# Expert weights in a ring of four 32 KB places instead of nine 16 KB slots, and the full-width item moved to the third pair

### Which function is being tuned?

```python
def moe_swiglu(x, w_router, b_router, wg, wu, wd):
    logits = (x @ w_router).astype(jnp.float32) + b_router.astype(jnp.float32)
    top_v, top_i = lax.top_k(logits, TOP_K)
    top_w = jax.nn.softmax(top_v, axis=-1)
    combine = jnp.sum(jax.nn.one_hot(top_i, N_EXPERTS, dtype=jnp.float32) * top_w[..., None], axis=-2)
    combine = combine.astype(x.dtype)
    out = jnp.zeros_like(x)
    for e in range(N_EXPERTS):
        out = out + combine[..., e:e + 1] * swiglu(x, wg[e], wu[e], wd[e])
    return out
```

### Which lines change?

The ring has four places of 32 KB a partition. A group of two successive units of one stream, kind and block is brought by one transfer and lands with one semaphore; a place is loaded again when both its units are used. The last d unit of the second block has a transfer of its own. The host lays the weights out so that a partition's row of a group is contiguous (32 KB; 24 KB for g and u in the second block). The first four groups (A g 0-1, A g 2-3, A u 0-1, A u 2-3) go to places 0, 3, 1 and 2, and wait for these events of the front:

```diff
             def ring_free(s):
 
-                if s in (0, 1, 2):
-                    sp.wait_ge(lo_ready, MOE_UNIT0 - 5 + 2 * s)
-                elif s == 7:
-                    sp.wait_ge(unit_done, MOE_UNIT0 - 4)
-                elif s in (4, 6):
+                if s == 0:
+                    sp.wait_ge(lo_ready, MOE_UNIT0 - 3)
+                elif s == 3:
                     sp.wait_ge(unit_done, MOE_UNIT0 - 1)
                 else:
                     sp.wait_ge(unit_done, MOE_UNIT0)
...
-            for n in LOADS:
+            for g in LOADS:
+                n = g[0]
                 p, b, stream, kind, q = UNITS[n]
...
-                if n in FIRST_SLOT:
+                if n in FIRST_PLACE:
                     ring_free(SLOT[n])
                 else:
                     sp.wait_ge(unit_done, done(BEFORE[n]))
-                fetch(SLOT[n], kind, b, expert_source(kind, b, q, experts[p, stream]), landing(n))
-
+                fetch(places[SLOT[n]][:, 0:len(g) * width_of(kind, b)], group_source(kind, b, q // 2, experts[p, stream]), landing(n))
```

```diff
+def groups():
+
+    out = {}
+    for n, (p, b, stream, kind, q) in enumerate(UNITS):
+        out.setdefault((p, b, stream, kind, q // 2), []).append(n)
+    return list(out.values())
...
+def place_groups():
+
+    slot, use, before, offset, times = {}, {}, {}, {}, [0] * RING
+    holds = {}
+    for g in LOADS:
+        s = FIRST_PLACE[g[0]] if g[0] in FIRST_PLACE else min(holds, key=lambda r: holds[r])
+        before[g[0]] = holds.get(s)
+        for at, n in enumerate(g):
+            slot[n], use[n], offset[n] = s, times[s], at
         times[s] += 1
-        holds[s] = n
...
+        holds[s] = g[-1]
```

The sizes, and the order of the items (the capacity of 128 stands third among the wide ones):

```diff
-ITEM_CAP = [96, NARROW, FULL, NARROW, 96, NARROW, 96, NARROW]
-ITEM_RANK = [0, 4, 1, 5, 2, 6, 3, 7]
-SECOND = (0, 4)
+ITEM_CAP = [96, NARROW, 96, NARROW, FULL, NARROW, 96, NARROW]
+ITEM_RANK = [0, 4, 2, 5, 1, 6, 3, 7]
+SECOND = (0, 2)
...
-RING = 9
...
+RING = 4
+PLACE = 2 * EUNIT
...
-HIGH_PLACES = 2
-SPLIT_AHEAD = 3
...
+PARTS = 4
+PART = EUNIT // PARTS
+SPLIT_AHEAD = 1
```

```diff
             def products_split(n, b, kind, q):
 
                 o = SPLIT_ORDINAL[n]
-                for part in range(2):
+                for part in range(PARTS):
                     pe.wait_ge(lo_ready, part_count(o, part))
...
+                    if part < PARTS - 1:
+                        last.then_inc(part_done, 1)
                 last.then_inc(unit_done, 1)
...
                 for _ in range(n):
-                    mm(psum, parts[:, 0:P], parts[:, 0:HALF], start=True, stop=True)
-
-            unread(3, bank[1])
+                    mm(psum[:, 0:T], ident, cst[:, 0:T], start=True, stop=True)
+
+            unread(2, bank[1])
             turn(3, 1)
-            unread(3, bank[1])
+            unread(2, bank[1])
```

More of the change, by code:

```diff
@@ L162, with first_groups @@
 GATHER_B_FIRST = 2
-RING = 9
[L168 to L173, removed]
+RING = 4
+PLACE = 2 * EUNIT
+EXTRA_RING = 2 * RING
+def groups():
[3 more added lines that the diff above has]
+    return list(out.values())
+def first_groups(kind):
+    return [[AT[0, 0, "A", kind, q], AT[0, 0, "A", kind, q + 1]] for q in (0, 2)]
+FIRST_PLACE = {g[0]: s for g, s in zip(first_groups("g") + first_groups("u"), (0, 3, 1, 2))}
+LOADS = sorted(groups(), key=lambda g: (g[0] not in FIRST_PLACE, g[0]))
 def raw_place(n):
@@ L182 @@
 SPLIT_ORDINAL = {n: o for o, n in enumerate(SPLIT_AT)}
-HIGH_PLACES = 2
-SPLIT_AHEAD = 3
-def place_units():
-    slot, use, before, times = {}, {}, {}, [0] * RING
-    holds, high = {}, {}
-    for n in LOADS:
[L192 to L198, removed]
-        times[s] += 1
-        holds[s] = n
[L201 to L208, removed]
+PARTS = 4
[9 more added lines that the diff above has]
+            slot[n], use[n], offset[n] = s, times[s], at
+        times[s] += 1
+        holds[s] = g[-1]
+        assert before[g[0]] is None or before[g[0]] < g[0]
+    return slot, use, before, offset
+SLOT, USE, BEFORE, OFFSET = place_groups()
 C_ID, C_TRI, C_ONES = 0, 128, 256
@@ L448, in build @@
         fetched = [sem(f"fetched{n}") for n in range(RING)]
+        extra_in = [sem(f"extra_in{n}") for n in range(EXTRA_RING)]
         x_in = [[sem(f"x_in{t}_{n}") for n in range(2)] for t in range(TT)]
@@ L539, in raw_of, with group_source, extra_source, unit_place @@
         def raw_of(n):
-            c0 = raw_place(n) % 2 * UNIT
-            return ring[raw_place(n) // 2][:, c0:c0 + UNIT]
+            c0 = raw_place(n) % 4 * UNIT
+            return places[raw_place(n) // 4][:, c0:c0 + UNIT]
         def banks_of(n, count, width):
             return psum[:, n:n + count, 0:width]
-        def expert_source(kind, b, q, e):
-            return wd_exp[e, sum(DOWN_UNITS[:b]) + q] if kind == "d" else (wgu_0, wgu_1)[b][e, "gu".index(kind), q]
+        def group_source(kind, b, q, e):
+            if kind == "d":
+                return wd_1b[e] if (b, q) == (1, 1) else wd_0[e, 2 * b + q]
+            return (wgu_0, wgu_1)[b][e, "gu".index(kind), q]
+        def extra_source(kind, b, q, e):
+            c0 = q % 2 * width_of(kind, b)
+            return group_source(kind, b, q // 2, e)[:, c0:c0 + width_of(kind, b)]
+        def unit_place(n):
+            p, b, stream, kind, q = UNITS[n]
+            return slice(OFFSET[n] * width_of(kind, b), (OFFSET[n] + 1) * width_of(kind, b))
+        def weights(n):
+            return places[SLOT[n]][:, unit_place(n)]
+        def extra_place(u):
+            return places[u % EXTRA_RING // 2][:, u % 2 * EUNIT:(u % 2 + 1) * EUNIT]
         def parts_of(n, width):
```

111 lines of the change are left out of this document (55 added, 56 removed).

### Where does the old version spend its time?

The page is one execution under the profiler, slowest core; times in us unless marked ns, Lnnn a source line. Parts: engine busy times, 40 slices in busy tenths (PEclk is TensorE's granted clock), DMA queues, the critical chain, the costliest instruction groups (busy, mean ns, idle before and its releaser), DMA issues.

```text
span 1242.9 us, 20424 instructions
## 1 busy us (share of the span) xinstructions
PE 1210.8 (97%) x9111; PEld 739.0 (59%) x9111; DVE 449.2 (36%) x622; ACT 335.1 (27%) x386; POOL 90.3 (7%) x108
## 2 busy tenths in 40 slices
PE   8999999999999999999999999999999999999996
PEld 7987888887988534444556667633343443353452
DVE  5988654548895401000554644500100010000013
ACT  5666343444462000000443544400000000010001
POOL 0761000000570000000000000000000000000000
PEclk9999999999998999999999999999999999999999
DMA  9746555553356899999989999999999999999993
GB/s 371 282 168 245 176 199 186 187 181 144 117 205 269 347 386 426 420 426 427 428 357 429 426 406 412 428 426 427 428 424 423 428 426 427 427 428 424 425 426 143
DMA packets 38841, 426.58 MB, mean 343 GB/s; under 512 B 4320, under 2 KB 4448, under 8 KB 7392
## 3 DMA queue, kind: packets, MB, share of 16 engines
q1 hardware_dynamic: 37440, 421.06, 82.4%
q0 software_dynamic: 1024, 3.67, 0.9%
q10 hardware_dynamic: 288, 0.52, 0.1%
HBM read 424.19 MB, written 1.05 MB: 342 GB/s over the span
## 4 chain that ended last, share of the span: by engine, by line
PE 81%; DMA 8%; DVE 5%; ACT 2%; issue 2%; POOL 1%; SPq 0%; DVEq 0%; POOLq 0%; ACTq 0%
PE bank L2228 14%; PE bank L2257 14%; PE bank L1825 10%; PE bank L1827 10%; PE bank L1826 10%; PE bank L2219 8%; PE bank L2249 8%; DMA ring<-in_wgu 5%; DMA ring<-in_wd_exp 2%; PE bank L2137 2%; DVE w_lo L1199 1%; PE bank L2160 1%; PE bank L2264 1%; DVE arena L1282 1%; DMA ring<-in_front 1%
## 5 line engine op out<-in xcount | busy, mean ns | idle before, releaser
L2228 PE MATMUL bank<-ring,arena 128*32 128x512 f32 (+1 forms) x2304 | 220.2, 540 | 1.1 <-issue 0.7
L2257 PE MATMUL bank<-ring,arena 128*64 128x384 f32 (+1 forms) x1024 | 198.4, 542 | 1.2 <-DMA ring<-in_wgu 1.2
L1673 DVE TENSOR_TENSOR arena<-arena,bank 128x1536 f32<-128x1536 f32 (+4 forms) x16 | 22.1, 1379 | 429.0 <-PE bank L2228 351.9
L2228 PEld LDWEIGHTS bank<-ring,arena 128*32 128x32 f32 x2304 | 76.0, 110 | 142.8 <-issue 140.8
L1199 DVE TENSOR_TENSOR w_lo<-ring,w_hi 128x2048 fp32r<-128x2048 f32 x60 | 139.0, 2322 | 53.6 <-PE bank L1827 46.3
L2257 PEld LDWEIGHTS bank<-ring,arena 128*64 128x64 f32 x1024 | 71.2, 137 | 120.9 <-issue 117.2
L831 ACT CAST w_hi<-ring 128x2048 fp32r<-128x2048 f32 x60 | 114.0, 1910 | 73.9 <-PE bank L1827 65.0
L1700 DVE TENSOR_TENSOR ring_fast<-ring,ring_fast 128x2048 fp32r<-128x2048 f32 (+1 forms) x46 | 94.5, 2103 | 68.6 <-ACT ring_fast L1091 68.6
L2219 PE MATMUL bank<-ring,arena 128*32 128x256 f32 x2016 | 112.1, 380 | 3.5 <-DMA ring<-in_wd_exp 3.5
L2249 PE MATMUL bank<-ring,arena 128*64 128x512 f32 x448 | 99.7, 596 | 1.0 <-DMA ring<-in_wd_exp 1.0
L2219 PEld LDWEIGHTS bank<-ring,arena 128*32 128x32 f32 x2016 | 66.6, 110 | 47.3 <-issue 9.5
(11 more groups left out here) (263 smaller groups left out, 1379.2 us busy)
## 6 DMA issues: line engine op xcount, KB each, us to landing
ring<-in_wgu SPq DMA_DIRECT2D x64, 2048.0 KB, 19.0
ring<-in_wd_exp SPq DMA_DIRECT2D x56, 2048.0 KB, 23.9
ring<-in_wgu SPq DMA_DIRECT2D x64, 1536.0 KB, 19.5
ring<-in_front SPq DMA_DIRECT2D x60, 1024.0 KB, 4.9
arena<-in_ln POOLq DMA_DIRECT2D x6, 512.0 KB, 4.8
ring<-in_front SPq DMA_DIRECT2D x4, 256.0 KB, 5.4
tokens<-in_x_rows SPq DMA_DIRECT2D x1, 1024.0 KB, 23.2
ring<-in_ln SPq DMA_DIRECT2D x2, 512.0 KB, 22.5
```

The source lines that it names most:

```text
L2228: last = mm(bank[WORK_A + g][j * SIDE:(j + 1) * SIDE, 0:QUARTER[b]], left, w[:, c0:c0 + QUARTER[b]], start=k == 0, stop=k == DK - 1)
L2257: last = mm(bank[(GATE_B if kind == "g" else UP_B) + m][h * NARROW:(h + 1) * NARROW, 0:QUARTER[b]], xg_n[:, k, :], w[:, c0:c0 + QUARTER[b] ...
```

### What were the times without the change?

| | |
|---|---|
| median of 3 runs | 1245.68 us (1244.95 to 1245.99) |
| profiled execution, its own time | 1244.69 us |
| its span | 1242.9 us |
| TensorE busy | 1210.8 us, 97% |
| bytes moved by DMA | 426.58 MB |

### What did the forecast say?

TensorE and the weight stream were taken as nearly balanced, with the stream setting the end. End +10.4, clock +1.6 and long rows -4 gave +8.0 us on the 1245.7 median: 1253.7 us, range 1247.5 to 1260.5.

### Faster or slower?

The edit cost 0.90% of the run time.

The changed kernel takes 1254.84 us, the median of 4 runs (1254.28 to 1255.41), against 1245.32 us (1243.05 to 1245.99, 4 runs) of the kernel before on the same chip. The ratio is 1.0090, with a 95% interval of 1.0075 to 1.0105. The forecast was 1253.7 us. The profiled execution took 1255.41 us with a span of 1253.5 us, 10.7 and 10.6 us more than before.

What follows compares the result with a forecast made beforehand.

Steps and rivals of the forecast that it cites:

- The start of the stream: First groups of the expert stage: queue empty 4.5 and 4.4 us, TensorE newly waiting 5.9 us for B g 2-3.
- The end: Last block: A u 0-1 lands late, at 1168.9 us, then 70.6 us of work, ending at 1239.5, +10.4 us.
- The clock: Matmuls behind the new first wait run at half clock: bounds 0 and 3.3 us, taken as +1.6 us.
- The long rows: Weight stream: halving the number of rows saves 0 to 9 us, taken as -4 us.
- One sign that I had named for being wrong: Steady weight stream: the prediction is wrong if its rate leaves 420 to 430 GB/s.
- The small gaps: DMA queue over the ten groups after the start: small empty gaps, put at 2 us together.
- The filler matmuls: Filler matmuls on the chain, two shorter ones in another format: -1.3 to +1.3 us, taken as 0.
- The split, one unit ahead: Wide units of the split item: quarter parts take 1.05 and 1.2 us and keep pace with TensorE, cost 0.
- Moving the item: Split item later in the program: costs nothing, only moves where the stock of landed units is used.
- That TensorE decides because the stream gets faster: Rival on the whole stream: long rows save 9 us or more, +0.2 to +3.5, 1246 to 1249 us; chance 0.15.
- That the split falls behind: Rival in the split item: TensorE waits in each of 23 wide units, +14, 1260 us; chance 0.12.
- The faster case: No wait for B g 2-3 and a stream at least 1% faster: 5.7 us earlier, 1240 us; chance 0.03.

Runs made afterwards that it cites:

- e5: The changed kernel run again with no edit, on another chip: 1253.6 us, 1.0087 of the kernel before.
- e6: The changed kernel with grouping undone: eight places of one unit, each loaded and freed singly, with the early events of before: 1242.1 us, 0.9989 of the kernel before.
- e9: The changed kernel with two transfers and two landings per place, rows of 16 KB, places still freed by twos: 1247.3 us, 1.0041 of the kernel before.
- e1: The changed kernel with the first pair's narrow gather moved from behind A g 2 to behind A g 3: 1254.3 us, 1.0082 of the kernel before.
- e11: The changed kernel with the late narrow gather, run again on another chip: 1251.0 us, 1.0059 of the kernel before.
- e3: The changed kernel with groups still one transfer and one landing, but each 32 KB row as two of 16 KB: 1257.4 us, 1.0114 of the kernel before.
- e2: The changed kernel with the item order of before, the split item back in the second pair: 1252.1 us, 1.0071 of the kernel before.
- e7: The kernel before with only the split item moved to the third pair: 1238.5 us, 0.9969 of the kernel before.
- e8: The kernel before with the split item moved, one slot for high parts, quarter parts and the split one unit ahead: 1238.9 us, 0.9963 of the kernel before.
- e12: The changed kernel with two transfers and landings per place, the late narrow gather and the last block reordered: 1247.1 us, 1.0036 of the kernel before.

### Why was the prediction right, and where its terms were not?

**The start of the stream** held. B g 2-3 landed at 451.7 us (said: 451.1), 12.7 us after its issue (12.9). The wait was 5.9 us (5.9) in the first run, 4.7 in e5. e6 shows that it belongs to the grouping, and e9 that most of it belongs to the landing of two units as one (two waits of 2.3 us together are left there).

```profile
L702 SPq DMA_DIRECT2D place<-in_wgu x1: 337/337/337, 439.0 to 439.0; - x1
...
DMA to landing us min/median/max: 12.7/12.7/12.7
```

**The end** held as a path: it goes through the landing of A u 0-1 of the last block, at 1150.85 + 19.17 = 1170.0 us (1168.9). The last matmul ended at 1232.66 + 7.04 = 1239.7 us. That this is nearly the 1239.5 of the sum without clock and long rows is luck: the work behind the landing took 69.6 us and not 70.6, and the terms below offset each other. The last fetch landed at 1210.9 + 17.6 = 1228.5 us, the number forecast, but not for the stated reasons, since the gain of the long rows was not in that number and ought to have made it earlier.

```profile
L702 SPq DMA_DIRECT2D place<-in_wd_1b x1: 333/333/333, 1210.9 to 1210.9; - x1
...
DMA to landing us min/median/max: 17.6/17.6/17.6
```

**The clock** was mis-sized. The step took one stretch and 1.6 us. Three came, and one of them behind the expected wait; by their busy time at half clock they cost 3.50 / 2 + 3.40 / 2 + 3.21 / 2 = 5.1 us of matmuls. In e5 two came, 2.77 / 2 + 3.17 / 2 = 3.0 us. Not all of that reached the end, since a TensorE that is late waits less for the stream. The evidence that the step leaned on, that waits of up to 2.0 us leave the clock at 1.00, holds for those rows only: here a wait of 2.2 us was followed by half clock. The Trainium skill (TensorE: Matmul & The Clock Gate, HAM oscillation) says that a wait for a DMA between bursts of matmuls can bring the next burst to half clock. The changed kernel agrees in kind, with waits of 5.9, 2.2 and 2.7 us each followed by it; but the wait of 2.7 us in e5 and those of 3.4 and 3.7 us in e1 and e11 were followed by full clock. In size, the full 3.3 us that the prediction's sum by that rule had were too many for the first wait, since of its 6.9 us at half clock only 3.5 lay behind the wait, and too few for the three together.

**The long rows** gave less at the end than in the stream. A row of 32 KB travels whole (it was open whether it would be cut). Groups of 4 MB land 9.71 us apart in the steady stretch, and two transfers of 2 MB took 2 x 4.89 = 9.78; over some 80 groups that is about 6 us. Rows of 16 KB made the kernel 3 us slower in e3, and I had put in 4. So the term was of the right size, but by the last landing nothing of it is to be seen: gaps of 3 to 6 us that the sum did not have ate it. One sign that I had named for being wrong just came: the undisturbed window from 620 to 660 us has 431 GB/s, above the 420 to 430, though the stretch from 640 to 1120 us has 426. The Trainium skill (SBUF — State Buffer, The DMA setup-cost knee) advises the largest single transfer, and by its fit, an estimate, 4 MB would have a sixth more rate than 2 MB. With the queue kept full this case has 431 against 426 to 428 GB/s, and the kernel loses by the larger transfers.

**The small gaps** of the next groups were put at 2 us. Slices 15, 16 and 17 with 377, 393 and 408 GB/s, and the dips at 28 and 31, say that there was more. How much of it is places freed late by a TensorE at half clock, and how much the gaps alone, the runs don't tell apart.

**The filler matmuls** took 1.71 + 0.87 us on the chain against 1.28 + 0.70 of the kernel before (its second piece is not in the earlier trace rows). Between the two pieces, though, the chain took 0.91 against 1.42 us, so the whole is 3.49 against 3.40 us and the term of 0 held. The first expert matmul started 0.6 us later, 414.17 against 413.56, because the chain already reached the first filler 0.5 us later, at 398.99 against 398.45 us.

**The split, one unit ahead** held: no wait for VectorE in the third pair, and the durations of a quarter came out as said, 1224 and 1051 ns (1.2 and 1.05 us). This view is by form, 820 to 1030 us, and answers to the earlier trace rows.

```profile
L1725 DVE TENSOR_TENSOR place_fast<-place,high_place 128x1024 fp32r<-128x1024 f32 x60 | 72.3, 1224 | 33.1 <-ACT high_place L1116 31.9
...
L1116 ACT CAST high_place<-place 128x1024 fp32r<-128x1024 f32 x60 | 61.9, 1051 | 33.5 <-PE bank L1852 25.0 <-DMA place<-in_wd 5.3 <-DMA place<-in_wgu 3.3
```

**Moving the item** was put at nothing, with the reason that it only moves where the stock is used. For the changed kernel the value stands within the error (e2). The reason is wrong for the kernel before: there the place in the program decided whether the queue ran empty, and that was worth 0.3% (e7). I had read the dip at slice 21 and left it unexplained.

**The total.** The sum was +8.0; the profiled execution has +10.7 and the medians have +9.5. The terms that were too small, the clock and the gaps, stand in part against a gain of the long rows in the stream that was larger than the 4 us put in; so the mechanism is borne out, and the closeness of the number is in part luck.

**The rivals.** That TensorE decides because the stream gets faster did not come: the chain ends through a transfer of the last block. That the split falls behind is excluded by e8 and by the waits: the changed kernel has none for VectorE in the third pair, and e3, e6 and e12 have one each of 0.9 to 1.0 us. The faster case needed the first wait to be missing, and it is there.

**Left open:** how much longer the waits would have been had the clock stayed up; why the wait at A d of the second pair is followed by half clock in the first run and not in e5, and why such a stretch lasts 3.4 us in one execution and 6.8 us in another (e11); and which difference costs the 0.26% from e8 to e6 (one place less for units, the spare in its stead, the filler matmuls, or the order of the first places). The profiles say only that it is 3.4 us more of waits for transfers and 1.0 us of a wait for VectorE.

### What carries over to other kernels?

With transfers queued as here, the grain of the ring costs at both of its ends: a unit is late by the unit that lands with it, and a place comes back late by the unit that is used with it. Here each was worth two to three times what the longer rows gave back (0.7% and 0.5% against 0.3%). Where a pair of transfers is the wish for other reasons, give each its own landing semaphore first. And look at a dip in the stream of an already tuned kernel before changing the ring: the faster version here is the kernel before with only the item moved (e7, 0.9969), and it beats both kernels.

### What did the runs show of the hardware that was not expected?

- A row of 32 KB is one packet, and took 1213 ns on its DMA engine; 24 KB took 912, 16 KB 611, 12 KB 461 and 8 KB 309. Each 8 KB more adds some 301 ns, and about 9 ns are left over for a row, where I had worked out 13.
- The granted clock fell to 0.50 behind a wait of 2.2 us in the changed kernel and stayed at 1.00 behind 2.0 us in the kernel before, 2.7 us in e5, 3.4 us in e1 and 3.7 us in e11: the length of the wait alone does not tell. The stretches were 3.4 or 6.8 to 6.9 us long.
- One kernel, that of e1 and e11, had executions from 1246.2 to 1255.9 us, on two chips, and its two profiled ones have half-clock stretches in different places.
